# A hybrid transformer layer on one core: the MoBA copies behind the last w_out load, and a new order of the work ahead of attention

## The chip, the cores and the metric

One NeuronCore of one Trainium2 chip runs the whole program. The metric is the device time of one execution, in microseconds. The core has five engines with a queue of instructions each, which are issued in order: TensorE (PE, matmuls and transposes), VectorE (DVE), ScalarE (ACT), GpSimd (POOL) and SyncE (SP, which here only issues DMAs). Engines wait for each other by semaphores.

## The reference

The layer works on x of 512 tokens by 1024 features, in float32:

```
z   = rms_norm(x) @ w_in                      # 2964 columns, split over three groups of heads
MoBA   4 heads x 64:  softmax(q k^T / 8) v    # block-sparse; with 512 tokens: own block, and the one past block
mLSTM  4 heads x 128: chunkwise matrix memory, divided by max(|den|, exp(-m)), head-normalised, * sigmoid(lo)
NSA    4 heads x 64:  g0 * compressed + g1 * selected + g2 * window, one shared key/value head per branch
x   = x + rms_norm(concat(MoBA, mLSTM, NSA, each head-normalised) @ w_out)
out = x + rms_norm(relu(rms_norm(x) @ w1)^2 @ w2)
```

## The kernel before

**Precision.** Most matmuls are done as three: an operand is split in a high half (a copy in the fp32r type, by ScalarE) and a low half (the rest, by GpSimd or VectorE), and `mm3` adds high x high, high x low and low x high.

**Weights.** They come in chunks of 128 x 2048. SyncE loads a chunk in one of two raw buffers (`load_chunk`), ScalarE writes its high half to a ring (`high_half`), GpSimd its low half (`low_half`). A raw buffer is free when the low half of the chunk that was in it is done: the load of chunk `C_WO + 3` waits for the low half of `C_WO + 1`. On ScalarE the high half of `C_WO + 1` stands at u = 11 of the attention loop, those of `C_WO + 2` and `C_WO + 3` at u = 15 and 19.

**Ahead of attention.** The last projection is the second half of the MoBA keys, `half_feature(J_MK[1], ..., values_and_scores)`: eight steps k of three matmuls, and ahead of each step `values_and_scores(k)` puts other work: the mLSTM values (`ml_values(0)` to `(7)`), the compressed keys and values of NSA (`cmp_keys_values`), the first two scores and the compressed scores (`cmp_scores`). ScalarE takes the mLSTM values out of PSUM and squares them (`ml_evict`), VectorE sums the squares (`ml_sums`), works out divisors (`ml_divisors`) and an inverse root by a seed and three Newton steps (`rsqrt_seed`, `rsqrt_step`), and a last multiplication sets the semaphore `ml_rn`. GpSimd waits for it, and then scales the mLSTM output (8 operations, lines 749 and 752), then does the low halves of the MoBA queries and keys (`moba_low`, 8), then the low half of `C_WO + 1`.

**Attention.** There are six pairs of heads g (two of "sel", two of "win", two of "moba") with four query tiles i each; unit u = 4g + i, and two heads m per unit, so score s = 2u + m. All engines walk the same 24 units. For a score: PE does three matmuls (lines 2027 to 2029); VectorE takes the row maximum (`row_max`, 1453); ScalarE the exp with its sum (`exp`, 941) into one of three `probs` buffers; PE transposes it in 128-column blocks (`transposes`, 2118); VectorE (m = 0, 1495) or ScalarE (m = 1, 950) copies it to `pT`. PE runs four scores ahead: score(s + 4) is issued ahead of transposes(s). Once a pair's units are done, PE multiplies with the values (`values`, 2133), ScalarE copies the result (`copy_o`, 957), PE transposes it back (`back`, 2142) and VectorE scales it into y (`attn_out`). VectorE also has the compressed branch at u = 1 to 3 (`cmp_sums`, `cmp_gated`).

**The MoBA copies.** A MoBA score contracts over 128 partitions, which hold a head's high part of 64 rows and, in the other 64, a copy or the low part. These other halves are written by DMAs within SBUF, which SyncE issues: for each of the two pairs two queries (`mq_st`), two keys (`mk_st`) and two low keys (`mk_lo`, `mk_odd`), twelve of 128 KB. The first score of each MoBA pair (s = 32 and s = 40) waits on PE for its pair's six:

```
if br == "moba" and i == 0 and m == 0:
    pe.wait_ge(mk_in[p], 32)
    pe.wait_ge(mk_lo_ready, 2 * p + 2)
    pe.wait_ge(ml_in[p], 32)
    pe.wait_ge(mq_in[p], 32)
```

**SyncE's order before.** ..., the loads of `C_WO` to `C_WO + 2`, the twelve copies (each as soon as ScalarE's and GpSimd's parts of it are ready), the load of `C_WO + 3`, then four loads of xres, and the weights of the MLP.

Of the kernel before, what the change touches and what calls it, by code (L numbers as in the profile page):

```python
# [36 lines left out]
DV = 128  # L37
# [146 lines left out]
def build(nc, x, norm_g, gate_b, cmp_w1, cmp_w2, w_out, w1, w2, x_turned, w_groups, col_params, pe_turned, out):  # L184
    ctx = ExitStack()
    with ctx:
# [332 lines left out]
        def _(sp):  # L519
# [54 lines left out]
            def moba_copies():  # L574

                for kind, h in MB_ORDER:
                    p, m = divmod(h, 2)
                    if kind == "k":
                        sp.wait_ge(mk_hi, h + 1)
                        sp.dma_start(mk_st[p][half_rows(1 - m), m, :].bitcast(F32),  # L580
                                     mk_st[p][half_rows(m), m, :].bitcast(F32)).then_inc(mk_in[p], 16)
                        if m == 1:
                            sp.wait_ge(mk_lo_ready, 2 * p + 2)
                            for e in range(2):
                                sp.dma_start(mk_low(p, e)[half_rows(1 - e), :].bitcast(F32),
                                             mk_low(p, e)[half_rows(e), :].bitcast(F32)).then_inc(ml_in[p], 16)
                    else:
                        sp.wait_ge(mq_lo_ready, h + 1)
                        sp.dma_start(mq_st[half_rows(1 - m), h, :].bitcast(F32),
                                     mq_lo[half_rows(m), p, :].bitcast(F32)).then_inc(mq_in[p], 16)  # L590

            for c in CHUNK_ORDER[3:]:
                if c == C_WO + 3:
                    moba_copies()
                if c == C_WO:
                    for h in range(HEADS):
                        p, m = divmod(h, 2)
                        sp.wait_ge(nq_lo_ready, h + 1)
                        sp.dma_start(nq_st[half_rows(1 - m), h, :].bitcast(F32), nq_lo[half_rows(m), p, :].bitcast(F32)
                                     ).then_inc(nq_in[p], 16)  # L600
                if c == C_WO + 2:
                    sp.dma_start(gain_a[:], norm_g[0, 1:2, :].to_broadcast([P, D])).then_inc(gain1_in, 16)
                load_chunk(c)
# [23 lines left out]

            sp.wait_ge(s_done, 2 * NT * N_NSA)
# [154 lines left out]
        def _(act):  # L783
# [195 lines left out]
            for v in range(4):  # L979
                ml_evict(v)  # L980
# [3 lines left out]
            last.then_inc(kc_ready, 1)  # L984
            exp(0)
# [4 lines left out]
            for u in range(NU):  # L990
                g, i = divmod(u, NT)
                if g and i == 2:
# [3 lines left out]
                if u and u + 1 < NU:  # L996
                    exp(2 * u + 2)
# [183 lines left out]
        def _(dve):  # L1181
# [284 lines left out]
            for v in range(4):  # L1466
                ml_sums(v)
            cmp_values()
            row_max(0)
            row_max(1)  # L1470
            ml_divisors()
            rsqrt_seed(SS_ML, R_ML, DV)
            link(rsqrt_step(R_ML))
# [68 lines left out]
            for u in range(NU):  # L1542
# [6 lines left out]
                if u == 0:  # L1549
                    link(rsqrt_step(R_ML))  # L1550
                    link(rsqrt_step(R_ML))
                    rn = stat[:, R_ML:R_ML + 16]
                    nc.vector.tensor_tensor(rn, rn, den[:], ALU.mult).then_inc(ml_rn, 1)
# [8 lines left out]
                if g >= 2 and i == 1:  # L1562
                    head_sums(g - 2)
            last_pair = len(PAIRS) - 1
# [232 lines left out]
        def _(pe):  # L1797
# [258 lines left out]
            def values_and_scores(k):  # L2056

                if k == 1:
                    pe.wait_ge(*reads(J_ST + 1))
                    for u in range(4):  # L2060
                        ml_values(u)
                if k == 2:
                    for u in range(4, 8):
                        ml_values(u)
                if k == 3:
                    cmp_keys_values()
                if k == 4:
                    score(0)
                    score(1)
                if k == 5:  # L2070
# [291 lines left out]
```

## Time and profile before

| | us |
|---|---|
| time, median of 3 runs | 608.63 |
| lowest and highest | 608.61, 609.17 |
| the profiled execution's own time | 609.17 |
| its span, first to last instruction | 607.4 |
| PE busy in it | 595.8 |

The profile's page has the busy time of each engine as a share of the span; PEld is the load of the stationary operand, which overlaps PE. In the rows below times are microseconds from the span's start. A timeline row has the start, the time to the end of the group, the engine, the line of the kernel, the operation, output <- inputs by tile name, shapes, and how many are merged (x4); in brackets the idle time before it and what ended it. The granted clock (PEclk) is TensorE's, 1.00 at 2.4 GHz and 0.50 at 1.2 GHz.

### The profile page before, as it was taken

Reading aid. Unit: us, or ns where it says so; the run is one execution under the profiler, and the core shown is the slowest. Engines: PE = TensorE matmul, PEld = TensorE weight load, DVE = VectorE, ACT = ScalarE, POOL = GpSimd, SP = SyncE. Lnnn points to the kernel's source line nnn. Section 1 sums busy time; section 2 is a strip of 40 time slices with the busy share of each in tenths; the row PEclk is TensorE's granted clock in tenths of the full one; section 3 lists DMA queues with packets and bytes.
Section 4 is the critical chain, followed back from the end, with each engine's and each line's share of the span. In section 5 each row is a group of like instructions: output and inputs, shape, how many; then the busy total and the mean of one; then the engine's idle time right before and its main releaser. Section 6 shows DMA issues by size and latency. Waiting matters only on the chain.

```text
span 607.4 us, 8290 instructions
## 1 busy us (share of the span) xinstructions
PE 595.8 (98%) x3099; PEld 486.0 (80%) x3099; DVE 387.2 (64%) x665; ACT 300.2 (49%) x529; POOL 255.5 (42%) x137
## 2 busy tenths in 40 slices
PE   8999999999999999999999999999999999999995
PEld 5898888767766678899878888888888888888885
DVE  6414605255887882883899868576595685771657
ACT  6713414644489942563665536445445255453322
POOL 7563323553275520053258362632722625711611
PEclk9999999999999999999999999999999999999998
DMA  9743281364012830027134160430613503204002
GB/s 317 291 144 134 75 203 71 85 183 166 1 42 64 280 103 0 1 71 243 35 127 151 57 220 1 160 118 13 214 52 125 152 1 140 69 1 170 4 35 105
DMA packets 36580, 67.18 MB, mean 111 GB/s; under 512 B 2876, under 2 KB 23612, under 8 KB 35516
## 3 DMA queue, kind: packets, MB, share of 16 engines
q1 hardware_dynamic: 36236, 66.25, 33.5%
q8 instruction: 25, 0.41, 0.3%
q10 hardware_dynamic: 304, 0.39, 0.3%
q14 instruction: 15, 0.12, 0.1%
HBM read 62.18 MB, written 2.10 MB: 106 GB/s over the span
## 4 chain that ended last, share of the span: by engine, by line
PE 93%; ACT 2%; issue 2%; DVE 2%; DMA 1%; POOL 0%; SPq 0%; POOLq 0%; ACTq 0%; DVEq 0%
PE ps L1800 20%; PE ps L1802 20%; PE ps L1801 20%; PE ps L2266 7%; PE ps L2268 7%; PE ps L2267 7%; PE ps L2133 2%; PE ps L2118 2%; ACT probs L941 1%; DMA raw<-in_w_groups 1%; PE ps L2027 1%; PE ps L1996 1%; PE ps L2028 1%; PE ps L1966 1%; PE ps L2194 1%
## 5 line engine op out<-in xcount | busy, mean ns | idle before, releaser
L1800 PE MATMUL ps<-xT_h,ring_h 128*128 128x512 f32 (+1 forms) x384 | 144.9, 377 | 0.0
L1802 PE MATMUL ps<-xT_h,ring_l 128*128 128x512 f32 (+1 forms) x384 | 143.3, 373 | 0.0
L1801 PE MATMUL ps<-xT_l,ring_h 128*128 128x512 f32 (+1 forms) x384 | 143.2, 373 | 0.0
L768 POOL TENSOR_TENSOR ring_l<-raw_d,ring_h 128x1024 fp32r<-128x1024 f32 x25 | 67.3, 2698 | 129.9 <-ACT ring_h L1034 129.9
L768 POOL TENSOR_TENSOR ring_l<-raw,ring_h 128x1024 fp32r<-128x1024 f32 x31 | 76.7, 2499 | 77.4 <-DVE xres L1616 38.1
L694 POOL TENSOR_TENSOR ring_l<-raw,ring_h 128x512 fp32r<-128x512 f32 (+2 forms) x26 | 64.2, 2489 | 79.0 <-ACT ring_h L791 79.0
L1710 DVE TENSOR_TENSOR y<-ps,y 128x512 f32<-128x512 f32 x90 | 61.1, 688 | 51.0 <-PE ps L2268 50.7
L1800 PEld LDWEIGHTS ps<-xT_h,ring_h 128*128 128x128 f32 x384 | 72.4, 189 | 15.0 <-issue 2.4
L1802 PEld LDWEIGHTS ps<-xT_h,ring_l 128*128 128x128 f32 x384 | 72.4, 188 | 12.9
L1801 PEld LDWEIGHTS ps<-xT_l,ring_h 128*128 128x128 f32 x384 | 72.4, 189 | 12.4
L2266 PE MATMUL ps<-ring_h,a_h 128*128 128x512 f32 x196 | 76.8, 392 | 0.1
L2268 PE MATMUL ps<-ring_h,a_l 128*128 128x512 f32 x196 | 76.5, 390 | 0.0
L2267 PE MATMUL ps<-ring_l,a_h 128*128 128x512 f32 x196 | 76.4, 390 | 0.0
L1800 PE MATMUL ps<-ring_h,xT_h 128*128 128x512 f32 (+1 forms) x158 | 61.4, 388 | 0.4 <-POOL ring_l L703 0.4
L1802 PE MATMUL ps<-ring_h,xT_l 128*128 128x512 f32 (+1 forms) x158 | 60.3, 382 | 0.0
L1801 PE MATMUL ps<-ring_l,xT_h 128*128 128x512 f32 (+1 forms) x158 | 60.2, 381 | 0.0
L1034 ACT ACTIVATE ring_h<-raw 128x1024 fp32r<-128x1024 f32 x32 | 33.1, 1057 | 22.8 <-PE ps L2268 19.3
L2266 PEld LDWEIGHTS ps<-ring_h,a_h 128*128 128x128 f32 x196 | 36.8, 188 | 8.4 <-issue 0.7
L791 ACT ACTIVATE ring_h<-raw 128x2048 fp32r<-128x2048 f32 (+1 forms) x14 | 26.0, 1859 | 35.3 <-PE ps L1802 13.5
L1071 ACT ACTIVATE ps<-ps 128x512 f32<-128x512 f32 x32 | 18.7, 583 | 50.1 <-PE ps L1802 50.1
L2268 PEld LDWEIGHTS ps<-ring_h,a_l 128*128 128x128 f32 x196 | 36.8, 188 | 8.0
L2267 PEld LDWEIGHTS ps<-ring_l,a_h 128*128 128x128 f32 x196 | 36.8, 188 | 7.7
(277 smaller groups left out, 996.6 us busy)
## 6 DMA issues: line engine op xcount, KB each, us to landing
raw<-in_w_mlp SPq DMA_DIRECT2D x16, 1024.0 KB, 5.5
raw_d<-in_w_mlp SPq DMA_DIRECT2D x16, 1024.0 KB, 6.0
raw<-in_w_groups SPq DMA_DIRECT2D x8, 1024.0 KB, 4.7
xres<-in_x SPq DMA_DIRECT2D x8, 512.0 KB, 7.4
raw<-in_nsa_cmp_w SPq DMA_DIRECT2D x8, 512.0 KB, 6.4
raw<-in_w_groups SPq DMA_DIRECT2D x8, 256.0 KB, 5.7
raw<-in_w_out SPq DMA_DIRECT2D x2, 1024.0 KB, 5.2
raw<-in_w_out SPq DMA_DIRECT2D x4, 512.0 KB, 4.7
```

The costliest lines, as they stand in the source:

```text
L694: last = nc.gpsimd.tensor_tensor(ring_l[r][:, a:a + step], raw[c % RAW][:, a:a + step], ring_h[r][:, a:a + step].bitcast(F32), ALU.subtract)
L768: nc.gpsimd.tensor_tensor(slot(ring_l, n), slot_source(n), slot(ring_h, n).bitcast(F32), ALU.subtract).then_inc(lo_done, 1)
L791: nc.scalar.activation(ring_h[r][:, 0:n], raw[c % RAW][:, 0:n], ACT.Copy).then_inc(hi_done, 1)
L1034: nc.scalar.activation(slot(ring_h, n), slot_source(n), ACT.Copy).then_inc(hi_done, 1)
L1071: nc.scalar.activation(tile, tile, ACT.Relu).then_inc(relu_ready, 1)
L1710: nc.vector.tensor_tensor(ya, ps[:, product_bank(b, k) + s, :], ya, ALU.add).then_inc(acc_ready, 1)
L1800: nc.tensor.matmul(o, sh, mh, start=start, stop=False)
L1801: nc.tensor.matmul(o, sh, ml, start=False, stop=False)
L1802: return nc.tensor.matmul(o, sl, mh, start=False, stop=stop)
L2266: nc.tensor.matmul(o, ah, wh[:, q, :], start=fresh and q == 0, stop=not fresh, **go_on)
L2267: nc.tensor.matmul(o, ah, wl[:, q, :], start=False, stop=not fresh, **go_on)
L2268: last = nc.tensor.matmul(o, al, wh[:, q, :], start=False, stop=not fresh or q == 1, **go_on)
```

## The change

It moves the twelve MoBA copies of SyncE from ahead of the load of `C_WO + 3` to behind it (the loads of MLP weights and their helper functions, defined in between, issue nothing there). On PE it spreads the mLSTM values over k = 1 to 4, and moves the first scores from k = 4 to 5 and the compressed scores from k = 5 to 6. ScalarE and VectorE take the compressed keys and values between the second and the third group of mLSTM values. VectorE's inverse root for the mLSTM heads is put later: seed and first step from ahead of attention to u = 0, the second step to u = 2, the third and the last multiplication to u = 3. On ScalarE the exp of score 2u + 2 goes ahead of the copy of o.

```diff
--- before.py
+++ after.py
@@ -571,27 +571,7 @@
             for s in range(2):
                 sp.dma_start(w2k[:, :, s, :], cmp_w2[0, 0].rearrange("(t p) d -> p t d", p=P)).then_inc(small_in, 16)
             sp.dma_start(w2v[:], cmp_w2[0, 1].rearrange("(t p) d -> p t d", p=P)).then_inc(small_in, 16)
-            def moba_copies():
-
-                for kind, h in MB_ORDER:
-                    p, m = divmod(h, 2)
-                    if kind == "k":
-                        sp.wait_ge(mk_hi, h + 1)
-                        sp.dma_start(mk_st[p][half_rows(1 - m), m, :].bitcast(F32),
-                                     mk_st[p][half_rows(m), m, :].bitcast(F32)).then_inc(mk_in[p], 16)
-                        if m == 1:
-                            sp.wait_ge(mk_lo_ready, 2 * p + 2)
-                            for e in range(2):
-                                sp.dma_start(mk_low(p, e)[half_rows(1 - e), :].bitcast(F32),
-                                             mk_low(p, e)[half_rows(e), :].bitcast(F32)).then_inc(ml_in[p], 16)
-                    else:
-                        sp.wait_ge(mq_lo_ready, h + 1)
-                        sp.dma_start(mq_st[half_rows(1 - m), h, :].bitcast(F32),
-                                     mq_lo[half_rows(m), p, :].bitcast(F32)).then_inc(mq_in[p], 16)
-
             for c in CHUNK_ORDER[3:]:
-                if c == C_WO + 3:
-                    moba_copies()
                 if c == C_WO:
                     for h in range(HEADS):
                         p, m = divmod(h, 2)
@@ -625,6 +605,21 @@
                     dst, part = (raw_d[:, j], src[:, j]) if b == LAST else (raw_d[:, :, j], src[:, :, j])
                     sp.dma_start(dst.rearrange("p a n c -> p a (n c)"), part).then_inc(d_in[j], 16)
 
+            for kind, h in MB_ORDER:
+                p, m = divmod(h, 2)
+                if kind == "k":
+                    sp.wait_ge(mk_hi, h + 1)
+                    sp.dma_start(mk_st[p][half_rows(1 - m), m, :].bitcast(F32),
+                                 mk_st[p][half_rows(m), m, :].bitcast(F32)).then_inc(mk_in[p], 16)
+                    if m == 1:
+                        sp.wait_ge(mk_lo_ready, 2 * p + 2)
+                        for e in range(2):
+                            sp.dma_start(mk_low(p, e)[half_rows(1 - e), :].bitcast(F32),
+                                         mk_low(p, e)[half_rows(e), :].bitcast(F32)).then_inc(ml_in[p], 16)
+                else:
+                    sp.wait_ge(mq_lo_ready, h + 1)
+                    sp.dma_start(mq_st[half_rows(1 - m), h, :].bitcast(F32),
+                                 mq_lo[half_rows(m), p, :].bitcast(F32)).then_inc(mq_in[p], 16)
             sp.wait_ge(s_done, 2 * NT * N_NSA)
             for t in range(NT):
                 sp.dma_start(xres[:, t, :], x[0, t * P:(t + 1) * P, :]).then_inc(late_in, 16)
@@ -976,12 +971,14 @@
             high_half(C_WO)
             act.wait_ge(gelu_arg, 1)
             nc.scalar.activation(cg[:, 3], cg[:, 2], ACT.Exp, scale=-1.5957691216057308).then_inc(gelu_exp, 1)
-            for v in range(4):
-                ml_evict(v)
+            ml_evict(0)
+            ml_evict(1)
             act.wait_ge(kv_cmp, 2)
             for m in range(2):
                 last = nc.scalar.activation(kc2[half_rows(m), m, :], ps[half_rows(m), KV_BANK, 0:NP_], ACT.Copy)
             last.then_inc(kc_ready, 1)
+            ml_evict(2)
+            ml_evict(3)
             exp(0)
             exp(1)
             act.wait_ge(cs_sub, 1)
@@ -989,12 +986,12 @@
             exp(2)
             for u in range(NU):
                 g, i = divmod(u, NT)
+                if u and u + 1 < NU:
+                    exp(2 * u + 2)
                 if g and i == 2:
                     if g == 1:
                         act.wait_ge(ml_ss, 4)
                     copy_o(g - 1)
-                if u and u + 1 < NU:
-                    exp(2 * u + 2)
                 if u + 1 < NU:
                     exp(2 * u + 3)
                 copy_t(u)
@@ -1463,14 +1460,14 @@
 
             gelu()
             gelu_rest()
-            for v in range(4):
-                ml_sums(v)
+            ml_sums(0)
+            ml_sums(1)
             cmp_values()
+            ml_sums(2)
+            ml_sums(3)
             row_max(0)
             row_max(1)
             ml_divisors()
-            rsqrt_seed(SS_ML, R_ML, DV)
-            link(rsqrt_step(R_ML))
             cmp_max()
             mk_evict(1)
             row_max(2)
@@ -1547,10 +1544,8 @@
                     row_max(2 * u + 4)
                 copy_t(u)
                 if u == 0:
+                    rsqrt_seed(SS_ML, R_ML, DV)
                     link(rsqrt_step(R_ML))
-                    link(rsqrt_step(R_ML))
-                    rn = stat[:, R_ML:R_ML + 16]
-                    nc.vector.tensor_tensor(rn, rn, den[:], ALU.mult).then_inc(ml_rn, 1)
                 if u == 1:
                     cmp_sums()
                 if u in (2, 3):
@@ -1561,6 +1556,12 @@
                     coefficients(g - 1)
                 if g >= 2 and i == 1:
                     head_sums(g - 2)
+                if u == 2:
+                    link(rsqrt_step(R_ML))
+                if u == 3:
+                    link(rsqrt_step(R_ML))
+                    rn = stat[:, R_ML:R_ML + 16]
+                    nc.vector.tensor_tensor(rn, rn, den[:], ALU.mult).then_inc(ml_rn, 1)
             last_pair = len(PAIRS) - 1
             y_low(0)
             y_low(1)
@@ -2057,17 +2058,22 @@
 
                 if k == 1:
                     pe.wait_ge(*reads(J_ST + 1))
-                    for u in range(4):
-                        ml_values(u)
+                    ml_values(0)
+                    ml_values(1)
                 if k == 2:
-                    for u in range(4, 8):
-                        ml_values(u)
+                    ml_values(2)
+                    ml_values(3)
                 if k == 3:
                     cmp_keys_values()
+                    ml_values(4)
+                    ml_values(5)
                 if k == 4:
+                    ml_values(6)
+                    ml_values(7)
+                if k == 5:
                     score(0)
                     score(1)
-                if k == 5:
+                if k == 6:
                     cmp_scores()
 
             half_feature(J_MQ[0], C_MQ, 0, first_spreads)
```

## Rows read from the trace of the kernel before

**Rows 1.** The page: the span, and TensorE's busy time, share of the span and instructions.

```profile
span 607.4 us, 8290 instructions
PE 595.8 (98%) x3099; PEld 486.0 (80%) x3099; DVE 387.2 (64%) x665; ACT 300.2 (49%) x529; POOL 255.5 (42%) x137
```

**Rows 2.** Waits of TensorE (PE): who waited for whom; us in total, times, longest.

```profile
PE ps L2118 <- ACT probs L941: 1.1, 1, 1.1
PE ps L2118 <- ACT pT L950: 0.9, 5, 0.2
PE ps L2118 <- DVE pT L1495: 0.8, 1, 0.8
```

**Rows 3.** Busy time by window, projection's end and attention: busy us (instructions), granted clock, DMA share, GB/s.

```profile
core 0: us, PE busy (x) PEld busy (x) DVE busy (x) ACT busy (x) POOL busy (x), PEclk, DMA share, GB/s
142.00:159.50 17.50, 17.50 (x122) 14.65 (x121) 11.79 (x39) 6.86 (x16) 2.08 (x2) 1.00 0.18 61
159.50:172.00 12.50, 10.54 (x76) 8.22 (x74) 11.21 (x32) 8.06 (x27) 8.36 (x8) 1.00 0.01 2
172.00:194.20 22.20, 21.50 (x151) 14.12 (x151) 16.95 (x38) 19.77 (x56) 12.73 (x11) 1.00 0.31 72
194.20:218.40 24.20, 23.55 (x181) 16.88 (x180) 19.32 (x45) 22.12 (x60) 12.82 (x11) 1.00 0.70 233
```

**Rows 4.** Timeline of SyncE's DMA queue, 190 to 200 us: start, us, line, operation, how many.

```profile
190.73 0.60 SPq L585 DMA_DIRECT2D mk_odd<-mk_odd  x1
197.05 0.90 SPq L545 DMA_DIRECT2D raw<-in_w_out  x2
197.99 1.97 SPq L630 DMA_DIRECT2D xres<-in_x  x4
```

**Rows 5.** Timeline of TensorE, 191 to 195 us: start, us, operation, tiles, how many.

```profile
191.01 2.37 PE L2133 MATMUL ps<-pT,zB 128*64 128x512 f32 x16
194.27 0.36 PE L2027 MATMUL ps<-mk_st,mq_st 128*128 128x256 f32 x1
```

**Rows 6.** Timelines of GpSimd and of ScalarE, 163 to 198 us (with idle before, and releaser).

```profile
163.33 1.04 POOL L749 TENSOR_TENSOR hid<-hid,stat 128x512 f32<-128x512 f32 x1 [19.25 <-DVE stat L1553]
172.37 2.62 POOL L740 TENSOR_TENSOR mq_lo<-mqT,mq_st 64x512 fp32r<-64x512 f32 x2
192.04 4.99 POOL L694 TENSOR_TENSOR ring_l<-raw,ring_h 128x512 fp32r<-128x512 f32 x4 [1.84 <-ACT ring_h L791]
176.81 0.68 ACT L941 ACTIVATE probs<-ps,stat 128x512 f32<-128x512 f32 x1
189.98 1.91 ACT L791 ACTIVATE ring_h<-raw 128x2048 fp32r<-128x2048 f32 x1
```

**Rows 7.** DMA answers: issues (KB each, us to landing); landing of one line's copies; a window's traffic.

```profile
raw<-in_w_out SPq DMA_DIRECT2D x1, 512.0 KB, 5.6
nq_st<-nq_lo SPq DMA_DIRECT2D x1, 128.0 KB, 6.3
DMA to landing us min/median/max: 2.2/2.4/3.5
DMA packets 1001, 2.75 MB, mean 344 GB/s; under 512 B 74, under 2 KB 74, under 8 KB 1001
```

**Rows 8.** Busy time by window at the kernel's end, the columns of group 3.

```profile
601.20:603.00 1.80, 0.01 (x1) 0.00 (x0) 1.60 (x8) 1.22 (x5) 0.00 (x0) 1.00 0.05 17
603.00:604.00 1.00, 0.00 (x0) 0.00 (x0) 0.93 (x3) 0.51 (x1) 0.00 (x0) 1.00 0.00 0
604.00:605.00 1.00, 0.00 (x0) 0.00 (x0) 0.57 (x2) 0.00 (x0) 0.72 (x1) 0.60 0.00 0
```

**Rows 9.** Timeline of VectorE, 162 to 167 us.

```profile
162.87 0.17 DVE L1200 SCALAR_TENSOR_TENSOR stat<-wide,stat 128x16 f32<-128x16 f32 x1
163.08 0.17 DVE L1553 TENSOR_TENSOR stat<-stat,den 128x16 f32<-128x16 f32 x1
165.77 0.91 DVE L1437 TENSOR_TENSOR wide<-wide,gt 128x16 f32<-128x16 f32 x1
```

## The prediction, made before the changed kernel was run

> **What bounds the kernel now.** Start with the page's first part: TensorE (PE) is busy for 595.8 of 607.4 us [rows 1], so only two things can move the end: time in which PE waits, and work added to PE. The second view is the list of PE's waits. It holds 2.8 us inside attention: 1.1 us behind an exp of ScalarE, 0.8 us behind a pT copy of VectorE, and 0.9 us in five small waits for ScalarE's pT copies [rows 2]. The third view, the busy time by window, says where: none in the projection's end from 142 to 159.5 us (17.50 of 17.50 busy), 1.96 us from 159.5 to 172, 0.70 us up to 194.2, and 0.65 us up to 218.4 [rows 3]. These windows count the short stretches behind a semaphore too, so they total 3.3 us. That is all that a better order of attention can give back. The fourth view, the timeline of SyncE's queue, is the one that decides here. The last MoBA copy leaves at 190.73, the last chunk of w_out at 197.05, and the xres loads from 197.99 [rows 4]; PE's first matmul on a copied tile starts at 194.27 [rows 5]. It needs six of the twelve copies.
>
> **The change, edit by edit.**
>
> *SyncE's copies.* They move behind the load of the last w_out chunk. That load waits until the low half of chunk C_WO+1 is done, since it lands in the same raw buffer. That low half is GpSimd's 192.04 + 4.99 = 197.03, and it stands behind ScalarE's high half, 189.98 + 1.91 = 191.89 [rows 6]. The load's issue at 197.05 [rows 4] shows the wait. So the first copy can leave at 197.95, about where the first xres load leaves today. Six are needed for the first MoBA pair: two queries, two keys, two low keys. One issue costs SyncE about 0.49 us (four in 1.97) and the odd low key 0.60 [rows 4]. The sixth thus leaves at 197.99 + 5 x 0.49 = 200.44. Its landing is bounded from below by 2.2 us, what a copy takes on a quiet queue, hence 202.6; from above by 6.3 us, what an nq copy took that left right behind a megabyte of loads [rows 7], hence 206.7. I take a value from the bytes. The load is 2 x 512 KB and the six copies are 6 x 128 KB, 1.84 MB together. In the 198 to 206 window the queue moved 344 GB/s [rows 7], so 1.84 MB take 5.3 us; from 198.1, when that load's bytes begin (it lands 5.6 us after its issue), this ends at 203.4, and 0.5 us for the last completion gives 203.9. With the wake of PE: 204.0.
>
> PE issues in order. Its wait for these copies is in front of the score that starts at 194.27; behind it are the transposes of scores 28 to 47, the values of the later pairs and the output projection. Nothing of PE can go around it. ScalarE soon stops too (its exp of score 31 wants a probs buffer that PE's transposes free), then VectorE. So the stall is 204.0 - 194.3 = **9.7 us**, from 8.3 to 12.4 by the two bounds. The second pair's six copies leave by 203.5 and are wanted some 8.4 us of PE's work after the first pair's start, so they are hidden. The xres loads, the next in SyncE's order, leave about 6 us later (204) and are first read in the output stage, after 220; hidden.
>
> *PE's own order before attention.* Mlstm values go two by two, and the compressed keys, the first scores and the compressed scores one slot later. PE has no idle time there [rows 3], so spreading the same matmuls removes nothing; one more switch between kinds of matmul costs 0.1 us. What comes late instead is the compressed scores' end, some 0.7 us closer to the projection's end; VectorE's two operations on them (1.4 us) then end at 159.6 instead of 159.0, just before its next job, which waits for PE's end at 159.5. Cost 0, at most 0.5. ScalarE's and VectorE's split of the evictions follows PE's order, with over 3 us of idle time on ScalarE there; 0.
>
> *VectorE.* Its six seed and step instructions at 156 us leave a place where it then waits for PE anyway; 0. At u = 0 it does 6 small instructions instead of 7, 0.21 us apart [rows 9]: a gain of 0.2. The multiplication that sets ml_rn moves from 163.08 [rows 9] to u = 3. GpSimd then is idle during u = 1, and L1437, which took 0.91 us beside GpSimd's work where its neighbours of the same size take 0.17 [rows 9], gets short: a gain of 0.7 at the place where PE waits 1.1 us for what follows [rows 2]. Against it, u = 2 gets 3 instructions more (0.6 us) and u = 3 gets 4 (0.8 us), which fall into PE's stretch without waits; the row maxima behind them come at most 0.2 us late. I keep a gain of 0.5 of the 0.9; the bounds are a gain of 1.5 and a loss of 1.0 (both late runs in front of a maximum that PE wants).
>
> *GpSimd.* ml_rn comes at about 171.3 (cmp_gated's second half, 171.2 less 0.7, and four instructions). Eight mLSTM operations took 172.37 - 163.33 = 9.04 us, and eight MoBA low halves take 2.62 / 2 = 1.31 us each [rows 6]: 171.4 + 9.0 + 10.5 = 190.9. ScalarE's high half is ready at 191.9 - 0.5 = 191.4. So GpSimd is just in time with 0.5 us to spare, where before it had 1.84 us of idle time [rows 6]; if it is late, the low half, the load and the copies are late by as much. Its users at the far end (y's transposes at 212) have 30 us.
>
> *ScalarE.* The exp goes ahead of the copy of o. The sum of both is unchanged and PE needs both for its next two items; PE's transposes back start up to one exp later (0.68 us [rows 6]), of which the wait for that same exp hides most. 0, between a gain of 0.5 and a loss of 0.6.
>
> *The clock.* After PE's last matmul at 601.2 the granted clock stays 1.00 to 604 and is 0.60 in the next microsecond [rows 8]: after roughly 3 us without work it goes from 2.4 to 1.2 GHz. A stall of 9.7 us takes it down, and PE starts the MoBA scores at half speed. No row shows how it returns. At 0 the clock costs nothing; if it stayed low through attention's remaining 24 us, of which PE is busy 23.6 [rows 3], it would cost some 23 us. I take the value nearest to the rows that show the fall: low for about 4 us of work, 2 us lost. The Trainium skill (TensorE: Matmul & The Clock Gate, "What's actually happening") says that the default is the throttled clock and activity releases it, and its Terms give the penalty as the throttled time x (1 - K/N), a half here; by that the loss is half of the low stretch, and the rule speaks against any edit that opens a long gap.
>
> By another page (DMA: Bandwidth & Descriptors, "Where 436 GB/s comes from") the ports carry 435 GB/s. The 1.84 MB would then take 4.2 us and the copies land 1.1 us earlier than at the 344 GB/s of the rows; I keep the row's rate.
>
> *Catch-up.* While PE waits, ScalarE finishes exps 29 and 30 and the copy of o. Of the 0.65 us that PE lost after 194.2 [rows 3] and the small waits around, 0.5 us may vanish; bounds 0 and 1.
>
> **Sum.** 9.7 (stall) + 2.0 (clock) - 0.5 (front of attention) - 0.5 (catch-up) = +10.7 us. The profiled execution took 609.17 us (a span of 607.4 and 1.8 us around it), so 619.9. It is the slowest of the three; the median is 0.54 us lower, 608.63, so 619.3, say **619.4 us**.
>
> **Rivals.**
> 1. *The copies are hidden and the front's gain stays (faster).* Place: PE's wait at the first MoBA score. It would need the last of the six to land before PE's 194.3 - 0.5 = 193.8, that is to leave by 191.6, 8.8 us earlier than worked out; it decides from the point at which the load of the last chunk is issued by 188.2 instead of 197.05. Only a raw buffer free by then would do it, and the one it waits for is read until 197.03 [rows 6]. Time 608.6 - 0.5 = 608.1, with all 2.8 us of PE's waits [rows 2] gone 605.8. Chance 0.03.
> 2. *The stall without the clock's price.* The clock comes back at once, or the stretch behind is bound by ScalarE (22.12 of 24.20 us busy [rows 3]), so half speed hardly shows; the copies land at the low bound, 202.6. 8.3 - 1 = +7.3: 615.9. For it: ScalarE's share. Against it: PE is the fuller of the two. Chance 0.17.
> 3. *GpSimd is the new bound.* VectorE's instructions with two SBUF inputs and GpSimd's operations get in each other's way (L1437's 0.91 us beside 0.17), and GpSimd now works from 171 to 191 without a break; its low half starts 1 to 2 us late, and everything behind it: 620.9. Chance 0.15.
> 4. *The clock stays low for long*, through a good part of MoBA: half of 12 us or more, 623 to 631. Chance 0.07.
> 5. *The edits in the front cost more than 0.2 us alone but the stall is absorbed* (same): some earlier wait of PE covers the copies. None of 9 us is there. Chance 0.02.
>
> **How the numbers follow.** The forecast has 0.56, the rivals 0.03, 0.17, 0.15, 0.07 and 0.02. The forecast's own terms reach from 617 to 622; with rivals 2 and 3 inside, the range is 616.0 to 623.0, which leaves out some 0.15. A measurement of this kernel tells about 0.2% (1.2 us) from no change. Slower by more than that: 0.95; same: 0.02; faster: 0.03.
>
> **What the changed profile would show.** In SyncE's timeline the twelve copies behind the w_out load near 197; in PE's, a gap of 9 to 10 us in front of the first matmul on mk_st and mq_st, put down to a DMA or to issue; in the windows behind it, a granted clock below 1.00 for some microseconds and longer MoBA matmuls; between 159.5 and 172 about 1 us less idle time on PE; GpSimd busy without a break from 171 to 196, with its four-part low half beginning near 191.5. Wrong would be: a first MoBA score before 200 us; a low half that begins before 189; or PE's gap there and the same end, which would mean that PE did not bound what follows.

## The result and the profile after

| | before | after |
|---|---|---|
| median, us | 608.62 (4 runs) | 623.35 (4 runs) |
| lowest and highest | 608.08, 609.17 | 622.73, 623.84 |
| ratio, 95% interval | | 1.0242 [1.0224, 1.0260] |

The kernel is slower by 14.7 us, where 10.8 were forecast (619.4 against 608.63), which is 0.35 us above the forecast's range. The profiled execution of the kernel after took 622.89 us. Its page, the first part and two rows of the part in 40 slices (15.5 us each, busy share and granted clock in tenths):

```profile
span 621.1 us, 8292 instructions
...
PE 597.1 (96%) x3099; PEld 487.8 (79%) x3099; DVE 387.3 (62%) x665; ACT 300.5 (48%) x529; POOL 256.4 (41%) x137
...
PE   8999999999994799999999999999999999999995
...
PEclk9999999999998799999999999999999999999998
```

PE's busy time is about what it was (595.8 in [rows 1]), 1.3 us more; the span is 13.7 longer. The new time is one hole in the 13th and 14th slices, and under it the clock falls. The waits of PE put a name to the hole (who waited for whom; us in total, times, longest):

```profile
PE ps L2028 <- DMA mk_odd<-mk_odd: 12.2, 1, 12.2
...
PE ps L2148 <- ACT oT L952: 1.1, 2, 0.5
PE ps L2124 <- DVE pT L1492: 0.7, 1, 0.7
PE ps L2124 <- ACT pT L945: 0.6, 3, 0.2
PE ps L2139 <- DVE y L1521: 0.4, 2, 0.3
PE ps L2124 <- ACT probs L936: 0.4, 1, 0.4
```

One wait of 12.2 us for the last of the six copies has come in, behind a DMA, as the prediction had it. The three small ones of [rows 2] are 0.7, 0.6 and 0.4 instead of 0.8, 0.9 and 1.1: 1.1 us less. In their place the values' transposes back wait 1.1 us for ScalarE's copy of o, and the values 0.4 us for VectorE's y. Attention's internal waits are thus traded, not removed. SyncE's queue (start, us, line, operation):

```profile
195.85 0.88 SPq L545 DMA_DIRECT2D raw<-in_w_out  x2
196.78 1.11 SPq L621 DMA_DIRECT2D mq_st<-mq_lo  x2
197.94 1.25 SPq L612 DMA_DIRECT2D mk_st<-mk_st  x2
199.23 0.60 SPq L617 DMA_DIRECT2D mk_lo<-mk_lo  x1
199.87 0.61 SPq L617 DMA_DIRECT2D mk_odd<-mk_odd  x1
200.52 1.28 SPq L621 DMA_DIRECT2D mq_st<-mq_lo  x2
...
204.41 2.03 SPq L625 DMA_DIRECT2D xres<-in_x  x4
```

The load leaves at 195.85, and the first copy 0.93 us behind it. This execution ran about 1 us ahead of the one before from its first ten microseconds on, and 1.05 us at the first attention score, so on that one's scale these are 196.90 and 197.83, where 197.05 and 197.95 were expected ([rows 4] has the xres loads there). The copies are not issued at the 0.49 us taken from xres: from 196.78 to 199.87 there are five steps of 0.62. TensorE (start, us, line, operation, tiles):

```profile
192.83 0.39 PE L2124 MATMUL ps<-ident,probs 128*128 128x128 f32 x2
205.40 0.55 PE L2028 MATMUL ps<-mk_st,mq_st 128*128 128x256 f32 x1 [12.18 <-DMA mk_odd<-mk_odd]
...
206.59 0.56 PE L2028 MATMUL ps<-mk_st,mq_st 128*128 128x256 f32 x1
...
212.82 2.38 PE L2139 MATMUL ps<-pT,zB 128*64 128x512 f32 x16
```

In [rows 5] the score starts at 194.27, 0.14 us behind the start of the transposes in front of it (194.13). Here these transposes start at 192.83 and the score at 205.40: a stall of 12.43 us. Behind it the next score comes 1.19 us later; before it came 0.64 us later, and the same matmul takes 0.55 us instead of 0.36. The windows show why (busy us and instructions of PE, PEld, DVE, ACT, POOL; granted clock; DMA share; GB/s):

```profile
158.43:170.95 12.52, 11.38 (x78) 8.57 (x78) 11.83 (x39) 8.49 (x28) 0.77 (x1) 1.00 0.01 2
194.20:200.00 5.80, 0.00 (x0) 0.00 (x0) 0.00 (x0) 0.59 (x3) 1.63 (x2) 0.73 0.42 124
200.00:202.00 2.00, 0.00 (x0) 0.00 (x0) 0.00 (x0) 0.00 (x0) 0.00 (x0) 0.50 1.08 324
202.00:204.00 2.00, 0.00 (x0) 0.00 (x0) 0.00 (x0) 0.00 (x0) 0.00 (x0) 0.50 1.06 295
...
206.00:208.00 2.00, 2.00 (x12) 1.91 (x12) 1.14 (x3) 0.78 (x2) 0.00 (x0) 0.50 1.03 281
208.00:210.00 2.00, 2.00 (x12) 1.91 (x12) 0.42 (x1) 0.84 (x3) 0.00 (x0) 0.50 1.03 412
210.00:212.00 2.00, 2.00 (x16) 1.63 (x15) 1.53 (x3) 1.15 (x4) 0.00 (x0) 0.87 0.91 363
```

Three things are to be read here. In the first 12.52 us of attention, which is the second window of [rows 3] shifted by the 1.05 us, PE is busy for 11.38 us instead of some 10.5; its idle time there fell by 0.8 us, where the prediction had about 1. While PE waits, nothing else computes, and the queue moves 324 and 295 GB/s at a full engine share. And the granted clock is 0.50, 1.2 GHz, until shortly after 210, for some 5 us of work behind the stall; it is 1.00 from 212 on. GpSimd, last, runs without idle time from its first mLSTM operation (start, us; the bracket is the idle time before) to the end of the low half at 195.83:

```profile
170.18 1.04 POOL L744 TENSOR_TENSOR hid<-hid,stat 128x512 f32<-128x512 f32 x1 [27.28 <-DVE stat L1564]
...
190.88 4.95 POOL L689 TENSOR_TENSOR ring_l<-raw,ring_h 128x512 fp32r<-128x512 f32 x4
```

**The balance.** Measured from PE's first attention score (159.48 before, 158.43 after), which takes the 1.05 us of the start out:

| stretch of PE's work | before | after | difference |
|---|---|---|---|
| to the transposes ahead of the first MoBA score | 34.65 | 34.40 | -0.25 |
| from there to that score | 0.14 | 12.57 | +12.43 |
| from it to the values of the fourth pair | 5.18 | 7.42 | +2.24 |
| from these values to the next pair's | 8.58 | 8.57 | 0 |
| from there to the end of the span | 399.4 | 399.7 | +0.34 |
| sum | | | +14.75 |

The medians differ by 14.7. So there are two large terms, a stall of 12.4 us and 2.2 us at half clock, and nothing of them is given back later. The 0.34 us at the end lie behind the last matmul: it starts at 600.94 before and at 614.28 after, and the span ends 6.5 and 6.9 us later. Experiment 5 comes back to them.

### The profile page after: what moved, and what is told of

It is laid out like the page before. It is cut to its first block, busy times and chain, and to the rows that moved or that the text cites. A ratio compares the mean times of both kernels' runs of the same rounds, so it can differ in the third digit from the quotient of the medians.

```text
span 621.1 us, 8292 instructions
## 1 busy us (share of the span) xinstructions
PE 597.1 (96%) x3099; PEld 487.8 (79%) x3099; DVE 387.3 (62%) x665; ACT 300.5 (48%) x529; POOL 256.4 (41%) x137
## 4 chain that ended last, share of the span: by engine, by line
PE 89%; POOL 4%; DVE 2%; issue 2%; DMA 1%; ACT 1%; SPq 1%; POOLq 0%; DVEq 0%; ACTq 0%
PE ps L1801 20%; PE ps L1803 19%; PE ps L1802 19%; PE ps L2272 7%; PE ps L2273 7%; PE ps L2274 7%; PE ps L2124 1%; POOL mq_lo L735 1%; DMA mk_odd<-mk_odd 1%; POOL ring_l L689 1%; POOL y L747 1%; PE ps L2139 1%; PE ps L1967 1%; POOL hid L744 1%; PE ps L1997 1%
```

## The experiments

Every kernel here computes the whole layer; where one does extra work it is said. Each ratio is against runs of the kernel before on the same chip. Ten kernels were run.

### 1. SyncE's order alone

The kernel before with the first two hunks of the change (the twelve copies behind the load) and nothing else:

```diff
-                if c == C_WO + 3:
-                    moba_copies()
...
+            for kind, h in MB_ORDER:
+                ...
```

> The kernel before with one edit alone: the twelve MoBA copies behind the load of the last w_out chunk. Theory A (the whole loss is this order on SyncE; the other edits are worth a few tenths): +14.5 to +15.5 us against before (about 623.5 to 624), a gap of TensorE of 12 to 12.6 us ahead of the first MoBA score, the granted clock at 0.50 when it resumes. Theory B (the other edits, by keeping GpSimd busy from 170 to 196 us, delay the low half and with it the load and the copies): the copies leave earlier than with all edits, the gap is 2 us or more shorter and the loss 12 us or less.

Measured: 623.44 us (623.03 to 623.95), ratio 1.0242 [1.0227, 1.0258]. Waits of PE:

```profile
PE ps L2022 <- DMA mk_odd<-mk_odd: 12.2, 1, 12.2
...
PE ps L2113 <- ACT probs L936: 1.1, 1, 1.1
```

The whole loss is there: the kernel after has the same ratio, and the same stall to 0.04 us (12.61 against 12.57 behind the transposes). PE's three small waits stand as in [rows 2]. The rival that GpSimd, which the other edits fill up, is the new bound falls with it: here it has 1.84 us of idle time ahead of the low half again, and the loss is the same.

### 2. All other edits, the copies restored

The kernel after with `moba_copies()` back ahead of the load.

> The changed kernel with SyncE's old order (copies ahead of the last w_out load) and all other edits. Theory A (in the trace of the changed kernel TensorE reached its first MoBA score 0.24 us earlier relative to the end of the projection): 0.2 to 0.6 us below before, a change within what can be told. Theory B (the edits bring the 1 us or more by which that trace was ahead at 158 us): 1 us or more below before. Theory C (the exp ahead of the copy of o costs 0.5 us in each of five pairs once no stall hides it): 0.5 to 1.5 us above before.

Measured: 608.65 us against 608.54, 11 runs of it, ratio 1.0001 [0.9993, 1.0010]. The edits in front of attention and inside it are worth nothing that can be measured in time. The forecast's gain of 0.5 us lies just outside the interval (0.9993 is -0.4 us). Three more runs ask whether two opposed parts hide in this zero.

### 3. The same without ScalarE's swap

As experiment 2, and the exp back behind `copy_o`.

> As the kernel with the copies restored, and ScalarE's copy of o again ahead of the exp. Theory A (TensorE waited 0.54 us for the copy of o in two pairs of the changed trace, and those waits go): 0.5 to 1.5 us below the kernel with the copies restored, so 0.8 to 2 us below before. Theory B (the two orders are worth the same since ScalarE has to do both): within 0.3 us of it.

Measured: 608.37 us, ratio 0.9997 [0.9989, 1.0006]. That is 0.28 us below experiment 2, and not the 0.5 to 1.5 of the first theory, though PE's two waits for the copy of o are gone.

### 4. The swap alone

```diff
                 g, i = divmod(u, NT)
+                if u and u + 1 < NU:
+                    exp(2 * u + 2)
                 if g and i == 2:
...
                     copy_o(g - 1)
-                if u and u + 1 < NU:
-                    exp(2 * u + 2)
```

> The kernel before with ScalarE's exp ahead of the copy of o, nothing else. Theory A: 0.3 to 1.5 us above before, with TensorE waiting for oT at the transposes back. Theory B: within 0.3 us.

Measured: 608.93 us, ratio 1.0003 [0.9995, 1.0012]. Waits of PE:

```profile
PE ps L2142 <- ACT oT L957: 1.1, 2, 0.5
PE ps L2118 <- ACT probs L941: 1.1, 1, 1.1
```

The new 1.1 us are the swap's: two waits of about 0.5 us for the copy of o, which now comes behind an exp. The 1.1 us for `probs` of [rows 2] are still there. A wait in this list is not a loss by itself: PE's first MoBA score comes as soon as before (table below experiment 5).

### 5. The late inverse root alone

```diff
             ml_divisors()
-            rsqrt_seed(SS_ML, R_ML, DV)
-            link(rsqrt_step(R_ML))
...
                 if u == 0:
+                    rsqrt_seed(SS_ML, R_ML, DV)
                     link(rsqrt_step(R_ML))
-                    link(rsqrt_step(R_ML))
-                    rn = stat[:, R_ML:R_ML + 16]
-                    nc.vector.tensor_tensor(rn, rn, den[:], ALU.mult).then_inc(ml_rn, 1)
...
+                if u == 2:
+                    link(rsqrt_step(R_ML))
+                if u == 3:
+                    ...
```

> The kernel before with VectorE's inverse root for the mLSTM heads put later (seed and first step at u = 0, second at u = 2, third and ml_rn at u = 3), nothing else. Theory A (L1437 no longer runs beside GpSimd, 0.91 to 0.17 us, and u = 0 is one instruction shorter): 0.3 to 0.9 us below before at first, some of it given back where GpSimd's longer stretch meets VectorE's instructions with two SBUF inputs; net 0 to 0.7 us below. Theory B (GpSimd, busy without a break, delays the low half of the w_out chunk and more): above before.

Measured: 608.29 us, ratio 0.9996 [0.9987, 1.0005]. Waits of PE:

```profile
PE ps L2120 <- ACT probs L941: 0.4, 1, 0.4
```

The wait for `probs` goes from 1.1 to 0.4 us: the late root does what was worked out. By their medians the root gains some 0.3 us and the swap loses 0.4; both intervals hold zero, so the two are read from traces and not shown in time. The profiled executions of experiments 2 to 5, in us from PE's first attention score:

| kernel | to the first MoBA score | to the end of the span |
|---|---|---|
| before | 34.79 | 447.9 |
| all other edits (experiment 2) | 34.53 | 448.1 |
| the same without the swap (3) | 33.98 | 447.7 |
| the swap alone (4) | 34.80 | 448.1 |
| the late root alone (5) | 33.99 | 447.6 |

So two opposed parts do hide in the zero of experiment 2. The late root brings the MoBA scores 0.8 us nearer, and the swap, beside it, takes 0.55 of that back; by itself it moves nothing there. Of the 0.8 us only 0.3 reach the end: 0.16 go before the fourth values (5.34 against 5.18 us), and 0.36 behind the last matmul. From that matmul's start to the end of the span there are 6.5 us in the three kernels with the root in its old place (before, experiments 1 and 4), and 6.9 in all nine with the late root. Why it costs there is open.

### 6. What the clock costs: PE kept busy in the gap

The kernel after, with twelve matmuls on the identity put in front of the wait. They write the bank that the score then overwrites, and are extra work:

```diff
+                if s == 32:
+                    four = ident[:].rearrange("p (o q) -> p o q", o=1).to_broadcast([P, 4, P])
+                    for _ in range(12):
+                        nc.tensor.matmul(ps[:, S_BANK[s % 5], :], ident[:], four, start=True, stop=True)
```

> The changed kernel with twelve idle-filling matmuls of 128x512 (identity, into the bank of score 32, overwritten by it) on TensorE ahead of its wait for the copies. They should take about 10 us of the 12.2 us gap. Theory A (about 2.2 us of the loss is the clock, which falls in the gap and returns after about 5 us of work): the granted clock stays 1.00, the stretch from the first MoBA score to the values of pair 3 takes 5.2 us again instead of 7.4, and the time falls by 2 to 2.4 us to about 621. Theory B (the slower restart is ScalarE's and VectorE's refill, not the clock): no change within 0.4 us. If the matmuls outlast the copies, the gain is less by as much; the trace tells.

Measured: 622.18 us, ratio 1.0226 [1.0209, 1.0243]. This one is inconclusive: its four times were 620.58, 621.38, 622.99 and 623.08, too wide to be told from the kernel after. The profiled execution is the lowest of them; in it the twelve (10.46 us) leave a wait of 2.1 us, the clock stays up, and the stretch from the first MoBA score to the fourth values takes 5.01 us. The next kernel has 14, which fill the gap.

> As the kernel with TensorE kept busy, but fourteen filler matmuls instead of twelve. In that trace twelve took 10.5 us and left a gap of 2.1 us; the times of its runs spread from 620.6 to 623.1. Fourteen take 12.2 us and leave almost none. Theory A (the clock is worth 2.2 to 2.4 us, and the spread came from executions in which the remaining gap was longer or the clock fell in it): median 620.7 to 621.5 with a spread under 1.2 us. Theory B (the fillers themselves slow something else in some executions, or the clock is worth less than 1 us in time): median 622 or more, spread as before.

Measured: 621.23 us (620.91 to 621.50), ratio 1.0211 [1.0195, 1.0226]. Timeline of TensorE:

```profile
193.66 12.18 PE L2020 MATMUL ps<-ident 128*128 128x512 f32 x28
206.41 0.36 PE L2032 MATMUL ps<-mk_st,mq_st 128*128 128x256 f32 x1 [0.57 <-DMA mk_odd<-mk_odd]
...
211.42 2.37 PE L2143 MATMUL ps<-pT,zB 128*64 128x512 f32 x16
```

The 14 (28 records) keep PE at work from 193.66 to 205.84, then it waits 0.57 us. The score comes 0.4 us later than in the kernel after (47.36 us behind the first attention score, there 46.97; experiment 1 had 47.25), and the fourth values follow 5.01 us after it, as in the kernel before (5.18), not 7.42. In time, the difference to the kernel before is 12.9 us instead of 14.7: 1.9 us less by the medians, and with the 0.4 us by which the copies came later here that is the 2.2 to 2.4 us of the traces. The price is not the same each time: in the five profiled executions with a fallen clock (after, experiments 1, 7 twice, and 8) this stretch took 7.29 to 7.90 us. What is left is the stall.

### 7. Which bytes the copies wait for

The copies ahead of the load, but no sooner than the load could leave:

```diff
...
             for c in CHUNK_ORDER[3:]:
+                if c == C_WO + 3:
+                    sp.wait_ge(lo_done, split_no(c - RAW) + 1)
+                    moba_copies()
...
```

> The changed kernel, but SyncE first waits for the low half that frees the raw buffer, then issues the twelve copies, then the load. So the copies are as late as that wait makes them, with no load ahead of them on the queue. Theory A (two terms: the wait, and the megabyte ahead with the copies' own slow transfer, about 0.5 us each): the first copy leaves 0.9 us earlier, the sixth lands about 2.5 us after its issue instead of 5.3, the gap of TensorE is 8 to 9 us instead of 12.2, the time 619.5 to 620. Theory B (the copies' own transfer sets the landing, the load hardly matters): the gap shrinks by the 0.9 us of issue only, 622.3.

Measured: 619.18 us (618.94 to 619.77), ratio 1.0173 [1.0158, 1.0189]; PE's wait is 8.3 us. SyncE's queue, first and sixth copy of the first pair, and the windows in which they move:

```profile
196.10 1.11 SPq L589 DMA_DIRECT2D mq_st<-mq_lo  x2
...
199.17 0.60 SPq L585 DMA_DIRECT2D mk_odd<-mk_odd  x1
```

```profile
198.00:199.00 1.00, 0.00 (x0) 0.00 (x0) 0.00 (x0) 0.00 (x0) 0.00 (x0) 0.50 0.96 217
199.00:200.00 1.00, 0.00 (x0) 0.00 (x0) 0.00 (x0) 0.00 (x0) 0.00 (x0) 0.50 0.86 203
200.00:201.00 1.00, 0.00 (x0) 0.00 (x0) 0.00 (x0) 0.00 (x0) 0.00 (x0) 0.50 0.87 197
```

The sixth copy leaves at 199.17 and PE starts at 201.81, 2.64 us later; a copy lands 2.2 to 2.4 us after its issue. So the 12.2 us split in two: 8.3 us are the wait for the low half, six issues and one landing, and the other 3.9 us are the megabyte in front. The rates are the surprise. With only copies in the queue they move at 197 to 217 GB/s, with the DMA engines 86 to 96% busy. SyncE hands them over at much the same pace, 131 KB every 0.61 to 0.64 us, which is 205 to 215 GB/s, so this row alone does not say whether the engines or the issues set it. The Trainium skill (SBUF — State Buffer, "Door 1: The DMA port swizzle (why `[64,N]` ≈ `[32,N]`)") says that bandwidth follows how many of the 16 ports the partitions reach, and its table puts partitions 0 to 63 on eight of them; as an estimate, half of its 435 for all sixteen is some 217 GB/s. Each copy reads 64 partitions and writes the other 64, and the 217 of the fullest microsecond here would fit. But where more copies are in flight, behind the load, they go beyond it (242 and 248 GB/s below, 295 in the kernel after from 202 to 204), and the measurement decides: 217 is not their bound there. Half of the copies go from the upper 64 partitions to the lower and half the other way; whether that is why was not tried.

The next one asks whether the second pair's copies take bandwidth from the first:

```diff
             for kind, h in MB_ORDER:
                 p, m = divmod(h, 2)
+                if (kind, h) == ("q", 2):
+                    sp.wait_ge(mq_in[0], 32)
+                    sp.wait_ge(mk_in[0], 32)
+                    sp.wait_ge(ml_in[0], 32)
```

> The changed kernel, with SyncE waiting for the landing of the first pair's six copies before it issues the second pair's six. Theory A (the rings serve in order; what is issued later costs the earlier nothing, and each copy of 64 rows just takes about 0.5 us): the sixth copy lands as before, 5.3 us after its issue, the time stays within 0.4 us of 623.35 or rises a little where the second pair gets late. Theory B (later transfers share the engines with earlier ones: 2.36 MB had moved when the sixth landed, not the 1.84 MB of the load and six copies): the sixth lands 1 to 1.7 us earlier and the time falls by that.

Measured: 623.06 us, ratio 1.0234 [1.0219, 1.0249], with the wait at 12.21 us: no difference. Here, what is issued later does not hold up what was issued before. This run also has the cleanest reading of the traffic, since the load and six copies, issued from 196.26 to 200.9, are the only thing in the queue (microsecond windows, as above):

```profile
197.00:198.00 1.00, 0.00 (x0) 0.00 (x0) 0.00 (x0) 0.00 (x0) 0.00 (x0) 0.53 0.79 94
198.00:199.00 1.00, 0.00 (x0) 0.00 (x0) 0.00 (x0) 0.00 (x0) 0.00 (x0) 0.50 0.86 180
199.00:200.00 1.00, 0.00 (x0) 0.00 (x0) 0.00 (x0) 0.00 (x0) 0.00 (x0) 0.50 0.85 283
200.00:201.00 1.00, 0.00 (x0) 0.00 (x0) 0.00 (x0) 0.00 (x0) 0.00 (x0) 0.50 1.07 410
201.00:202.00 1.00, 0.00 (x0) 0.00 (x0) 0.00 (x0) 0.00 (x0) 0.00 (x0) 0.50 1.09 272
202.00:203.00 1.00, 0.00 (x0) 0.00 (x0) 0.00 (x0) 0.00 (x0) 0.00 (x0) 0.50 1.06 242
203.00:204.00 1.00, 0.00 (x0) 0.00 (x0) 0.00 (x0) 0.00 (x0) 0.00 (x0) 0.50 1.04 248
204.00:205.00 1.00, 0.00 (x0) 0.00 (x0) 0.00 (x0) 0.00 (x0) 0.00 (x0) 0.50 0.45 107
```

The sum over these is 1.84 MB, the load and the six copies. By windows of 0.2 us the first bytes move at about 197.3 and the last at about 204.9: 7.6 us, 242 GB/s. In the first four microseconds come 0.97 MB, while the rate climbs from 94 to 410 GB/s. Behind it the rate is 272 GB/s, with the last of the load in it, and then 242 and 248 for copies alone, with shares above 1.00: the DMA engines are full, at a rate well under the 344 GB/s of [rows 7]. PE's first score stands at 205.85, 0.95 us after the last bytes.

### 8. Half the bytes

The kernel after with each of the first pair's six copies cut in two: columns 0 to 255 go first, the rest behind all six, with a wait of its own ahead of the fifth MoBA score.

```diff
...
+            copies(MB_ORDER[:4], slice(0, 256), None)
+            copies(MB_ORDER[:4], slice(256, SEQ), dup_in)
+            copies(MB_ORDER[4:], slice(0, SEQ), None)
...
+                if br == "moba" and p == 0 and i == 2 and m == 0:
+                    pe.wait_ge(dup_in, 128)
```

> The changed kernel with the first pair's six copies cut in two: first the columns 0 to 255 of all six (64 KB each), which its first four scores need, then columns 256 to 511 of all six, waited for ahead of the fifth score; then the second pair. Theory A (behind the load the bytes of a copy set its turn: six copies of 128 KB take about 3.1 us of the engines, half of that at 64 KB): the sixth lands about 1.5 us earlier, the gap of TensorE is 10.4 to 11 us and the time 621.5 to 622.2. Theory B (the number of copies and packets or the issue at 0.64 us each sets it): the gap stays 12.0 to 12.4 us, the time 623 or more.

Measured: 620.38 us (619.97 to 621.61), ratio 1.0195 [1.0178, 1.0212]; the wait is 10.18 us. SyncE's queue, first and sixth issue:

```profile
197.58 1.11 SPq L622 DMA_DIRECT2D mq_st<-mq_lo  x2
...
200.65 0.60 SPq L618 DMA_DIRECT2D mk_odd<-mk_odd  x1
```

The six issues take as long as before (3.07 us from the first to the sixth, 3.09 in the kernel after), but PE starts 3.54 us after the sixth instead of 5.53. With 0.39 MB fewer bytes ahead, it starts 2.0 us earlier: bytes, not issues, set the end of the stall. PE does not wait for the second halves. The medians give 2.7 us less loss than in the kernel after (12.0 against 14.7) with an interval of about 1 us, and the profiled execution was the slowest of the four.

## Why the prediction was wrong in size and right in kind

**The place and its cause: right.** The stall stands at the first MoBA score, PE's wait is put down to `mk_odd`'s DMA, nothing of PE goes around it, ScalarE and VectorE stop with it. The load's and the first copy's issue came within 0.15 us of the forecast. The second pair and xres stayed hidden.

**The stall's length: the step that failed.** It was 12.4 us where 9.7 were forecast, 2.7 us short. It failed in the term of the landing. The prediction said "1.84 MB take 5.3 us", from 198.1 to 203.4, then "0.5 us for the last completion", by the 344 GB/s of a window in which the kernel before loads from HBM [rows 7]. Measured in experiment 7, the 1.84 MB took 7.6 us, 2.3 more, and the rate was too high for both parts of them. The first 0.97 MB, nearly the load, took 3.7 us where 344 GB/s gives 2.8, since the rate has to climb; the other 0.87 MB, nearly the copies, took 3.9 where it gives 2.5. The end was mis-sized too: 0.95 us from the last bytes to PE, where 0.6 was put, 0.35 more. The rest cancels: the front's 0.25, by which PE stood there sooner, and 0.2 by which the bytes began sooner. The issues, at 0.62 us instead of 0.49, were off as well, but by experiment 8 they did not decide. The prediction had an upper bound for the landing, 206.7, from a copy that took 6.3 us because it left right behind a megabyte of loads [rows 7]. That row was the same situation, and of this kind the trace of after has:

```profile
mk_odd<-mk_odd SPq DMA_DIRECT2D x1, 128.0 KB, 5.3
```

The sixth copy landed 5.3 us after its issue at 199.87, which is 206.2 on the other execution's scale. The prediction took its value from an average rate instead. Its range did hold the bound: with 12.4 for the stall its own sum gives 622.0. What carried the time on to 623.35 were the gains of 0.5 and 0.5 that came only as 0.25 and not at all, 0.2 more for the clock, and 0.3 at the kernel's end, where it had put nothing.

**The clock: right that it falls and costs; its size in part luck.** Forecast 2.0 us, between 0 and 23; the trace gives 2.2, and experiment 6 bears it out. The forecast's "low for about 4 us of work" was some 5. No row had shown how the clock returns, so the 4 us were chosen and not derived. The Trainium skill (TensorE: Matmul & The Clock Gate, "What's actually happening") has activity release the throttled clock, and its "Terms" give the penalty as half of the low stretch: some 5 us of work at 0.50 cost 2.24 us, a little under half, so the trace roughly agrees. ScalarE did not cover for it, so that rival 2 (no price of the clock) has nothing for it.

**The other page's rate: wrong direction.** By the 435 GB/s of the Trainium skill (DMA: Bandwidth & Descriptors, "Where 436 GB/s comes from") the copies would have landed 1.1 us sooner than forecast; the sixth landed 2.3 us later than its forecast of 203.9. That section gives 435 for traffic within SBUF and about 358 for loads from HBM, and the forecast had put the 435 on both. The measurement differs from it for the copies: they moved at 242 and 248 GB/s (experiment 7).

**The front of attention: -0.5 forecast; -0.25 in the trace, nothing in time** (experiment 2). VectorE's part came out as worked out, and a little more: its instruction on L1437, 0.91 us beside GpSimd [rows 9], takes 0.18 with GpSimd idle (L1434 in the kernel after), the wait for `probs` shrank by 0.7, and the late root brings the MoBA scores 0.8 us nearer (experiment 5). But ScalarE's swap, which the prediction put at 0, brings two waits of 0.54 us for the copy of o and takes 0.55 of the 0.8 back. The prediction had that cost as a bound (a loss of 0.6) and took the middle. The 0.3 us that go with the late root at the kernel's end it did not have.

**GpSimd: half right.** It works from 170.2 to 195.8 without a break, as forecast. The spare 0.5 us isn't there: its low half starts 0.6 us after ScalarE's high half is done (190.28) where it took 0.15 before, so it is late by some 0.4 us. But ScalarE's high half is done 0.56 us sooner on the scale of the first attention score, and the load is not late: it leaves 37.42 us behind that score, and left 37.57 behind it before. Experiment 1, which has the idle time back, loses the same 14.7 us. Rival 3 (1 to 2 us from there) doesn't hold.

**The catch-up: -0.5 forecast, not seen.** The stretch behind the clock's return takes what it took before (8.57 against 8.58 us). Why the work that ScalarE had in hand at 194 brings nothing was not looked into by a run; ScalarE was idle for 12.24 us as well, with its own score's transposes as what it waited for.

By sizes: +2.7 on the stall, +0.2 on the clock, +0.25 on the front, +0.5 on the catch-up, +0.3 at the end, together +4.0 on the +10.7: 14.7, as by the medians.

## What to carry to other kernels

Before a DMA is moved behind another in a queue, ask what the late one waits for, and price its landing from a row of the same kind in the same place (a copy behind a load), not from an average rate: here the row at hand said 206.7, the rate said 203.9, and it was 206.2 on the same scale. A PE gap of this length cost another 2.1 to 2.7 us here, since the next 5 us of matmuls ran at the lower clock. And of two small edits that change one engine's waits each is worth a run by itself: the late root brought PE 0.8 us forward, the swap took 0.55 of it back, and together they read as nothing. The list of waits alone would not have said so: by itself the swap added 1.1 us to it and moved PE's first MoBA score by 0.01 us.

## What the runs showed of the hardware

- Copies of 64 partitions of SBUF into the other 64 moved at 197 to 217 GB/s with only such copies in the queue, each issued 0.61 to 0.64 us behind the last, at 242 and 248 behind a load (both experiment 7) and at 295 with all twelve behind it (the kernel after, 202 to 204). Loads moved at up to 410.
- One issue of such a copy takes SyncE 0.60 us, and six came at an average step of 0.61 to 0.62, also with no load ahead of them (experiment 7). The four xres loads had 0.49 [rows 4].
- After PE had been idle for 12.2 us, or 8.3 (experiment 7), the clock was 0.50, and 14 matmuls on an identity in the gap kept it at 1.00. That was worth 2 us against the kernel after; the copies in their old place are worth 14.7.
- What stays open: why a load's first microseconds move at 94 and 180 GB/s with the engines' share at 0.79 and 0.86; what sets the copies' rate behind a load; why the late root lengthens the kernel's end by 0.36 us; and why the twelve fillers gave times 2.5 us apart while the fourteen gave 0.6.
